# Two-layer hybrid diffusion step on one core: a new order around attention, and a mean-square path through ones and PSUM

**Trace summary.** The page is one execution under the profiler, slowest core; times in us unless marked ns, Lnnn a source line. Parts: engine busy times, 40 slices in busy tenths (PEclk is TensorE's granted clock), DMA queues, the critical chain, the costliest instruction groups (busy, mean ns, idle before and its releaser), DMA issues.

```text
span 3200.3 us, 59761 instructions
## 1 busy us (share of the span) xinstructions
PE 3041.0 (95%) x20172; PEld 2903.1 (91%) x20174; DVE 2355.4 (74%) x4251; ACT 1074.4 (34%) x1951; POOL 1267.1 (40%) x820
## 2 busy tenths in 40 slices
PE   4999989999999999999989999999999999999998
PEld 3999989899999999889989998898989999998898
DVE  6389653479988667998754995435889876589876
ACT  3333432335543222123333343333455322211232
POOL 0343322348840334445414332133588104344552
PEclk9999999999999999999989999999999999999999
DMA  6377622334673799999934775133357549999996
GB/s 230 130 231 251 220 86 75 110 100 163 235 264 125 287 353 360 367 360 416 390 137 157 246 251 165 60 118 99 119 171 280 199 146 348 366 353 367 384 412 255
DMA packets 163980, 750.88 MB, mean 235 GB/s; under 512 B 18064, under 2 KB 22544, under 8 KB 121872
## 3 DMA queue, kind: packets, MB, share of 16 engines
q1 hardware_dynamic: 119376, 467.98, 41.5%
q0 software_dynamic: 36864, 268.45, 21.5%
q10 hardware_dynamic: 7616, 12.98, 1.3%
HBM read 745.67 MB, written 3.67 MB: 234 GB/s over the span
## 4 chain that ended last, share of the span: by engine, by line
PE 66%; DVE 15%; issue 8%; DMA 4%; ACT 3%; POOL 2%; DVEq 1%; ACTq 0%; SPq 0%; POOLq 0%
PE bank L563 14%; PE bank L570 14%; PE bank L564 13%; PE bank L811 13%; DVE rowbuf L1667 3%; DMA raw<-panels 3%; DVE acc L1661 2%; PE bank L830 2%; PE bank L831 2%; PE bank L827 2%; ACT split_hi L405 2%; DVE split_lo L410 2%; POOL split_lo L410 2%; DVE hot L1715 1%; PE bank L803 1%
## 5 line engine op out<-in xcount | busy, mean ns | idle before, releaser
L563 PE MATMUL bank<-h_hi,split_hi 128*128 128x256 f32 (+1 forms) x3648 | 1063.4, 312 | 15.1 <-ACT split_hi L405 7.8
L410 POOL TENSOR_TENSOR split_lo<-raw,split_hi 128x1024 fp32r<-128x1024 f32 x254 | 683.9, 2696 | 946.8 <-ACT split_hi L405 945.4
L564 PE MATMUL bank<-h_lo,split_hi 128*128 128x256 f32 (+1 forms) x3648 | 1042.2, 307 | 0.0
L405 ACT ACTIVATE split_hi<-raw 128x1024 fp32r<-128x1024 f32 x512 | 543.0, 1061 | 1198.7 <-PE bank L570 939.3
L563 PEld LDWEIGHTS bank<-h_hi,split_hi 128*128 128x128 f32 x3648 | 697.6, 191 | 21.9 <-issue 8.9
L564 PEld LDWEIGHTS bank<-h_lo,split_hi 128*128 128x128 f32 x3648 | 697.5, 191 | 1.5
L410 DVE TENSOR_TENSOR split_lo<-raw,split_hi 128x1024 fp32r<-128x1024 f32 x258 | 326.9, 1267 | 441.1 <-ACT split_hi L405 440.8
L570 PE MATMUL bank<-h_hi,split_lo 128*128 128x256 f32 (+1 forms) x3648 | 601.5, 307 | 18.4 <-POOL split_lo L410 18.3
L811 PE MATMUL bank<-act_t,raw 128*128 (+1 forms) x2560 | 582.8, 381 | 0.0
L570 PEld LDWEIGHTS bank<-h_hi,split_lo 128*128 128x128 f32 x3648 | 545.6, 191 | 24.5 <-POOL split_lo L410 24.3
L811 PEld LDWEIGHTS bank<-act_t,raw 128*128 128x128 f32 x2560 | 475.9, 190 | 58.7
(11 more groups left out here) (204 smaller groups left out, 3508.7 us busy)
## 6 DMA issues: line engine op xcount, KB each, us to landing
raw<-panels SPq DMA_DIRECT2D x640, 512.0 KB, 4.0
mod_raw<-mod_panels SPq DMA_DIRECT2D x96, 512.0 KB, 4.3
act_t<-closing SPq DMA_DIRECT2D x32, 1024.0 KB, 8.9
raw<-closing SPq DMA_DIRECT2D x32, 1024.0 KB, 8.9
raw<-mod_panels SPq DMA_DIRECT2D x16, 512.0 KB, 3.4
bias<-bias_in ACTq DMA_DIRECT2D x16, 256.0 KB, 2.7
rowbuf<-rows,row_ring POOLq DMA_INDIRECT x256, 9.0
silu_c<-c_in SPq DMA_DIRECT2D x3, 1024.0 KB, 6.7
```

The source lines that it names most:

```text
L405: nc.scalar.activation(col(split_hi, s % 2, D), col(raw, slot, D), ACT.Copy).then_inc(hi_ready[s], 1)
L410: eng.tensor_tensor(col(split_lo, s % 2, D), col(raw, slot, D), col(split_hi, s % 2, D).bitcast(F32), ALU.subtract).then_inc(lo_ready[s], 1)
L563: mm(out, w_hi, rhs(rhs_hi, kk), start=(kk == 0), stop=False)
L564: mm(out, w_hi, rhs(rhs_lo, kk), start=False, stop=False)
```

**Old kernel.**

| what | us |
|---|---|
| median of three runs | 3196.34 |
| profiled execution, own time | 3202.11 |
| its span | 3200.3 |
| TensorE busy | 3041.0 (95%) |
| VectorE busy | 2355.4 (74%) |
| GpSimd busy | 1267.1 (40%) |
| ScalarE busy | 1074.4 (34%) |
| 395 to 486 us (attention, start of Fourier): TensorE busy | 80.17 of 91.00, granted clock 0.96 |
| 395 to 482 us: VectorE waits for GpSimd's masked bias (L1447) | 12.5 in 3 waits |
| 1602 to 1630 us (from layer 0 to layer 1): TensorE busy | 21.07 of 28.00, granted clock 0.73 |
| DMA rate over the span | 234 GB/s |

**Task.**

```python
def rmsnorm(x, g):
    y = xf * lax.rsqrt(jnp.mean(xf * xf, axis=-1, keepdims=True) + RMS_EPS)
    return (y * g.astype(jnp.float32)).astype(x.dtype)

def trunk_layer(x, mod, lp, attend):
    ...
    h = modulate(rmsnorm(x, g_mix), shift1, scale1)
    z = h @ w_in
    cb, cc, cx, q, k, v, f, gl = jnp.split(z, IN_SPLITS, axis=-1)
    y_conv = (cb * short_conv(cc * cx, conv_w)) @ w_conv_out
    ...
    y_att = attend(q, k, v) @ w_attn_out
    y_four = fourier_mix(f) @ w_four_out
    g = jax.nn.sigmoid(gl.astype(jnp.float32)).astype(x.dtype).reshape(B, S, N_BRANCH, D_MODEL)
    merged = g[:, :, 0] * y_conv + g[:, :, 1] * y_att + g[:, :, 2] * y_four
    x = x + gate1 * (merged @ w_o)
    h = modulate(rmsnorm(x, g_ffn), shift2, scale2)
    x = x + gate2 * peer_ffn(h, w_pq, sub_keys, peer_u, peer_v)
    return x, k, v
```

**Change tried.** The masks of heads 2 to 7 are added ahead of the panel splits of the same turn on GpSimd. In the last gate group VectorE defers one split and reads the scores of heads 0 and 1 first, and ScalarE defers one split until the exponentials of head 0. The loads of the Fourier table and the first biases, and the activation of the conditioning vectors, move behind ccx; the cache transfers move behind the first of the last two gate groups. At the start of a layer and at the end of the program, TensorE multiplies the squares by a whole tile of ones, so that the sums stand in all partitions; the root is taken of all 384 columns and the reciprocal is written into PSUM. The norm ahead of pq keeps its single columns, but spreads the reciprocals by broadcast weights and the identity. The second panel of a layer gets its low part from GpSimd instead of VectorE. The wait for `o_lo` moves from ahead of the first Fourier product to just ahead of the first write to the banks it guards.

```diff
     sq, o = place("sq", arena + 4 * TT * D, KT * T)
     hf, o = place("hf", o, KT * T)
-    ms, o = place("ms", o, 8)
-    rstd_diag, _ = place("rstd_diag", o, T)
-    root_of_mean, rstd_of = ms[:, 0:TT], ms[:, TT:2 * TT]
+    roots, o = place("roots", o, T)
+    rstd_of, _ = place("rstd_of", o, TT)
...
-        def add_squares(n, kk, b):
+        def add_squares(n, kk, b, n_is_mid=False):
 
             pe.wait_ge(squares, (n - 1) * KT + kk + 1)
-            for t in range(TT):
-                last = mm(bank[b][:, t:t + 1], col(sq, kk)[:, t * P:(t + 1) * P], ones[:, 0:1],
-                          start=(kk == 0 and t == 0), stop=(kk == KT - 1 and t == TT - 1))
+            if n_is_mid:
+                for t in range(TT):
+                    last = mm(bank[b][:, t:t + 1], col(sq, kk)[:, t * P:(t + 1) * P], ones[:, 0:1],
+                              start=(kk == 0 and t == 0), stop=(kk == KT - 1 and t == TT - 1))
+            else:
+                last = mm(bank[b][:, 0:T], ones[:, :], col(sq, kk), start=(kk == 0), stop=(kk == KT - 1))
             if kk == KT - 1:
                 last.then_inc(sums, 1)
 
-        def spread_rstd(n, b):
-
-            pe.wait_ge(diag_ready, n)
-            mm(bank[b + 1][:, 0:T], ones[:, :], rstd_diag[:, :], start=True, stop=True).then_inc(rstd_ready, 1)
+        def spread_rstd(l, b):
+
+            pe.wait_ge(rstd_of_ready, l + 1)
+            for t in range(TT):
+                last = mm(bank[b + 1][:, t * P:(t + 1) * P], rstd_of[:, t:t + 1].broadcast_to([P, P]), ident[:, :],
+                          start=True, stop=True)
+            last.then_inc(rstd_ready, 1)
...
@@ -625,7 +630,6 @@
         pe.wait_ge(consts_loaded, CONSTS * 16)
         for kk in range(KT):
             add_squares(1, kk, 2)
-        spread_rstd(1, 2)
         with pe.Fori(0, DEPTH) as l:
...
             pe.wait_ge(dft_loaded, (l + 1) * 16)
-            pe.wait_ge(o_lo, (l + 1) * HEADS)
             fourier_channels(0)
             for g in range(1, FG):
                 fourier_channels(g)
+                if g == 1:
+                    pe.wait_ge(o_lo, (l + 1) * HEADS)
                 fourier_tokens(g - 1)
...
@@ -746,10 +751,10 @@
             first_pair(l, "o", u_hi, u_lo, (mlo_ready, l * KT))
             for n in range(2, KT):
                 project(l, FIRST["o"] + n // SLOTS, n % SLOTS, u_hi, u_lo)
-                add_squares(2 * l + 2, n - 2, 4)
+                add_squares(2 * l + 2, n - 2, 4, n_is_mid=True)
             for n in (KT - 2, KT - 1):
-                add_squares(2 * l + 2, n, 4)
-            spread_rstd(2 * l + 2, 4)
+                add_squares(2 * l + 2, n, 4, n_is_mid=True)
+            spread_rstd(l, 4)
...
@@ -888,7 +893,6 @@
             last.then_inc(yt_ready, 1)
             for kk in range(KT):
                 add_squares(2 * l + 3, kk, 2)
-            spread_rstd(2 * l + 3, 2)
...
-        def root_of(n, b):
+        def root_of(n, b, cols):
             act.wait_ge(sums, n)
-            nc.scalar.activation(root_of_mean, bank[b][:, 0:TT], ACT.Sqrt, bias=eps, scale=1.0 / D).then_inc(root, 1)
+            nc.scalar.activation(roots[:, 0:cols], bank[b][:, 0:cols], ACT.Sqrt, bias=eps,
+                                 scale=1.0 / D).then_inc(root, 1)
...
         with act.Fori(0, DEPTH) as l:
-            root_of(2 * l + 1, 2)
             split_panel_hi(l, 0, 0)
+            root_of(2 * l + 1, 2, T)
             split_panel_hi(l, 0, 1)
             shift_input(l, 0)
-            act.dma_start(dft[:, :], dft_in).then_inc(dft_loaded, 16)
-            for h in range(2):
-                act.dma_start(col(bias, h, 2 * TS), bias_in[l * HEADS + h, :, :]).then_inc(bias_loaded[h], 16)
-            act.wait_ge(c_loaded, (l + 2) * 16)
-            nc.scalar.activation(silu_c[:, :], silu_c[:, :], ACT.Silu).then_inc(c_ready, 1)
...
                 group(l, local, store_cc)
 
+            act.dma_start(dft[:, :], dft_in).then_inc(dft_loaded, 16)
+            for h in range(2):
+                act.dma_start(col(bias, h, 2 * TS), bias_in[l * HEADS + h, :, :]).then_inc(bias_loaded[h], 16)
+            act.wait_ge(c_loaded, (l + 2) * 16)
+            nc.scalar.activation(silu_c[:, :], silu_c[:, :], ACT.Silu).then_inc(c_ready, 1)
...
             for first, turns, dst in ((0, 4, gate01), (4, 2, gate2)):
-                def gate_group(i):
+                def gate_group(i, last=False):
                     local = i + FIRST["gates"] + first
 
                     def store_gate(s):
                         out = product(l, local, s)
                         nc.scalar.activation(dst[:, bass.ds((i * SLOTS + s) * T, T)], out,
                                              ACT.Sigmoid).then_inc(bank_free[s], 1)
-                    group(l, local, store_gate)
+                    for s in range(SLOTS):
+                        if not (last and s == SLOTS - 1):
+                            split_panel_hi(l, *ahead(local, s))
+                        store_gate(s)
 
                 if first:
-                    for b in range(2):
-                        act.wait_ge(mod_used[b], (l + 1) * MOD_G * 2 + 1)
-                    for cache, src in ((kc, k_cache[l, :, :]), (vc, v_cache[l, :, :])):
-                        act.dma_start(cache[:, :], src).then_inc(kv_loaded, 16)
-                    wait_stored(act, l, "gates")
-                    act.dma_start(new_k[l, :, :, :], k.rearrange("p (h t) -> p h t", h=HEADS)[:, :, 0:TP]
-                                  ).then_inc(kv_out, 16)
                     for i in range(turns):
                         for h in (4 * i, 4 * i + 2):
                             act.wait_ge(vt_ready, l * HEADS + h + 1)
                             copy(col(v, h), bank[4 + h % 4][:, 0:T]).then_inc(vt_act, 1)
-                        gate_group(i)
+                        gate_group(i, last=(i == turns - 1))
+                        if i == 0:
+                            for b in range(2):
+                                act.wait_ge(mod_used[b], (l + 1) * MOD_G * 2 + 1)
+                            for cache, src in ((kc, k_cache[l, :, :]), (vc, v_cache[l, :, :])):
+                                act.dma_start(cache[:, :], src).then_inc(kv_loaded, 16)
+                            wait_stored(act, l, "gates")
+                            act.dma_start(new_k[l, :, :, :], k.rearrange("p (h t) -> p h t", h=HEADS)[:, :, 0:TP]
+                                          ).then_inc(kv_out, 16)
                 else:
                     with act.Fori(0, turns) as i:
                         gate_group(i)
...
-
-            act.wait_ge(vt_act, l * 4 + 4)
-            act.wait_ge(vt_dve, l * 4 + 4)
-            act.dma_start(new_v[l, :, :, :], v.rearrange("p (h t) -> p h t", h=HEADS)[:, :, 0:DH]
-                          ).then_inc(kv_out, 16)
...
             def exps(h):
...
             exps(0)
+            split_panel_hi(l, *ahead(FIRST["gates"] + COUNT["gates"] - 1, SLOTS - 1))
+            act.wait_ge(vt_act, l * 4 + 4)
+            act.wait_ge(vt_dve, l * 4 + 4)
+            act.dma_start(new_v[l, :, :, :], v.rearrange("p (h t) -> p h t", h=HEADS)[:, :, 0:DH]
+                          ).then_inc(kv_out, 16)
...
@@ -1179,7 +1189,7 @@
             for kk in range(KT):
                 act.wait_ge(x_updated, l * KT + kk + 2)
                 square(kk)
-        root_of(2 * DEPTH + 1, 2)
...
         with pool.Fori(0, DEPTH) as l:
             split_panel_lo(pool, l, 0, 0)
+            split_panel_lo(pool, l, 0, 1)
             with pool.Fori(FIRST["ccx"], FIRST["cb"]) as i:
...
             for h in range(HEADS):
+                if h + 2 < HEADS:
+                    add_mask(h + 2)
                 if h % 2 == 0:
                     split_panel_lo(pool, l, *ahead(FIRST["conv_out"] + h // SLOTS, h % SLOTS))
-                if h + 2 < HEADS:
-                    add_mask(h + 2)
...
-        def norm(n, b):
+        def norm(n):
 
             dve.wait_ge(root, n)
-            order.step(V.reciprocal(rstd_of, root_of_mean))
-            for t in range(TT):
-                last = V.tensor_scalar(rstd_diag[:, t * P:(t + 1) * P], ident[:, :], rstd_of[:, t:t + 1], None, ALU.mult)
-            last.then_inc(diag_ready, 1)
-
-        def modulate(l, half, b):
-
-            rstd = bank[b + 1]
-            dve.wait_ge(rstd_ready, 2 * l + half + 1)
+            order.step(V.reciprocal(bank[3][:, 0:T], roots[:, :]))
+
+        def norm_mid(l):
+
+            dve.wait_ge(root, 2 * l + 2)
+            V.reciprocal(rstd_of[:, :], roots[:, 0:TT]).then_inc(rstd_of_ready, 1)
+            dve.wait_ge(rstd_ready, l + 1)
+
+        def modulate(l, half, rstd):
...
         with dve.Fori(0, DEPTH) as l:
             layer = order.enter(l, 0, LAYER_STEPS)
             add_bias(l, SHIFT1 * KT, 2 * KT)
             make_gain(l, 0)
-            norm(2 * l + 1, 2)
-            split_panel_lo(dve, l, 0, 1)
-            modulate(l, 0, 2)
+            norm(2 * l + 1)
```

(24 more changed lines are left out.)

**Effect.** Run time went down by 1.4%.

The kernel after takes 3152.4 us, the median of four runs (3151.03 to 3158.28), against 3196.57 us before (3192.16 to 3200.68): ratio 0.9856, 95% interval 0.9837 to 0.9874, which is 44.2 us faster. The forecast was 3169 us and a range down to 3159.

A forecast was written before the change was run, and what follows sets the result against it. TensorE is busy for 95% of the span, so only its stops and short serial passages between stages can give time back. Attention 16 plus norms 12.6 minus 1.6 gives 27 us: 3169 us predicted, range 3159 to 3184.

The forecast's parts named there:

- the deduction for GpSimd's extra split: GpSimd's added panel split, running beside VectorE, may take back 1 to 2 us; 1.6 us was subtracted in the sum.
- Masks: Attention, even heads: adding masks ahead of GpSimd's panel splits takes back about 8 of 11.7 us of TensorE stops.
- First head: Attention's first head: the order exps, scores(1), normalize(0) leaves roughly 1.8 of 3.7 us stopped per layer, 4 us gained.
- Leading splits: TensorE's waits for leading panel splits: cache transfers behind the first gate group free ScalarE, about 4 of 7.8 us.
- Norms: Wider squares, no diagonal: boundary gains 5.5 us, program end 4, start 1.5, two middle norms 0.8 each; together 12.6.
- The way to slower: Later cache loads land late for scores(0), TensorE stands some 13 us per layer: about 3204 us; chance of slower 0.04.

**Why the kernel gained 44 us where 27 were forecast.**

**The main cause: TensorE's stops in attention went whole, and so did the low clock behind some of them.** The two attention stages are 28.1 us shorter: 19.4 us are idle time of TensorE and 8.7 are the same products running faster, at a granted clock of 1.00 in place of 0.96 and 0.94. The forecast counted 12 us there, all of it idle time. The largest part comes from the order of GpSimd's masks. With the masks put back behind the panel splits, and nothing else, the kernel took 3172.35 us, 20.0 more than the 3152.4 of the kernel after. VectorE then waits 4.2 us for the masks of heads 2, 4 and 6, TensorE stops 1.9 to 2.0 us, six times in all (11.7 us), and behind three of the six stops the products run at a lower clock: 0.66 in the 5 us slice around one, with 4.1 and 2.4 us more busy time in the two layers. Ten products that nothing reads, put into each stop of that kernel, brought the granted clock to 1.00 and made the attention stages 5.0 us shorter by the traces, though TensorE did more. So an idle TensorE, and not the order of the masks as such, made the products slow. The Trainium skill, "TensorE: Matmul & The Clock Gate", section "What's actually happening", puts it as a throttled default that activity releases, with 1.2 and 2.4 GHz as the two levels. The trace agrees with two levels: a pair of 256-column products takes 1.06 us where the clock is low and 0.60 where it is full, which it also is behind the other three stops.

Counted by the traces, the forecast of 27 us was short by 10.1 us for the order of the masks, 5.0 for the stop at the first head and 5.8 for the loads and the activation that moved behind ccx and had no term. It was too high by 1.2 us for the cache transfers and by 3.5 for the norms (11.0 after the deduction for GpSimd's extra split, 7.5 found). Together these are 16.2 of the 17.2 us between 27 and 44.2.

**Masks: right mechanism, term too small.** The forecast read the chain correctly (split, mask, scores, transposed probabilities, TensorE) and took back 8 of the 11.7 us. In the kernel after none of these stops is left: the whole 11.7 went, and 6.5 of clock with it. The term of 8 measured 20.0 by medians and 18.1 by traces. The profile before already had the hint: from 395 to 486 us TensorE's granted clock was 0.96, and it stood in the table beside a stage whose gain was summed from idle time alone.

**First head: the wait was misread.** The forecast took the 3.7 us stop for a wait on the chain of exponentials and normalized probabilities, to be halved by the new order. In the kernel before (start us, us, engine, line, operation, and in brackets the idle time before it and what released it):

```profile
402.60 1.06 ACT L405 ACTIVATE split_hi<-raw 128x1024 fp32r<-128x1024 f32 x1 [2.79 <-PE bank L570]
403.68 1.22 DVE L410 TENSOR_TENSOR split_lo<-raw,split_hi 128x1024 fp32r<-128x1024 f32 x1 [8.57 <-ACT split_hi L405]
...
406.22 0.49 PE L654 MATMUL bank<-qkvf 128*128 128x128 f32 x2 [3.73 <-DVE prob L1452]
```

L654 is the first product of scores(1), the scores of head 1, which can't write its banks until VectorE has read the scores of head 0 (L1452). VectorE was still held by a low split, whose leading split ScalarE can write only when TensorE is done with the last gate panel. Reading the scores ahead of that split removes the wait whole. In its place is a wait of 0.9 us ahead of the transposes. With the old start of attention alone the kernel took 3163.19 us, 10.8 more than after (9.0 by the traces), where 4 had been forecast.

**Leading splits: two of four stops were left out, and they were the dearer ones.** Of four stops of TensorE for ScalarE's leading split, 7.8 us, the forecast gave 4 to the cache transfers and nothing to the other two. Those stood at the start of ccx, behind the load of ScalarE's table (1.28 us) and an activation of 2048 columns (1.91 us) in ScalarE's order. With that block put back the kernel took 7.2 us more (5.8 by the traces); with the cache transfers put back 1.6 us more (2.8). The diff moves the block, and the forecast gave it no term.

**Norms: 12.6 us forecast less 1.6, 6.4 measured; this step missed downwards.** With all norms as before, the kernel took 3158.79 us, 6.4 more than after (7.5 by the traces). The products of the squares fell from 8.05 to 5.46 us as forecast. The wrong term was the reciprocal: root and reciprocal of 384 columns were to add 0.7 us together, and the reciprocal alone takes 2.56 us, against 0.18 for three columns, three times (start, boundary, end). A plain product of two 384-column tiles, one of them in PSUM, takes VectorE 0.55 us in this kernel, so the time isn't that of streaming 384 columns; whether writing to PSUM adds to it was not tried. The Trainium skill, "VectorE: DVE Perf Modes", section "First, the fixed hardware budget", has the reciprocal run on iterative divide operations with a repeat count of 8. The 2.56 us, nearly five times a product, are in line with that and don't prove it. At the boundary ScalarE's 1.06 us split, now ahead of the root, comes on top, as ScalarE reaches it only 2.33 us after its last square. From the last sum to the first scaled x the new path is 0.8 us longer than the old one (5.5 against 4.7), despite the missing diagonal, product and VectorE split. From kernel to kernel the norm at the boundary gained 1.8 us, where 5.5 were forecast, and the norm at the end 2.1 and not 4. That layer 1 gained 3.6 us more just behind its norm, from the moved block, brings the sum near the forecast by luck. What became of the 1.6 us deducted for GpSimd's extra split was not measured by itself.

**The way to slower** was that the key and value caches, loaded later, would land late for the scores of head 0. They didn't: in the kernel after no stop stands between the gate panels and the scores.

**What to carry to other kernels.**

Where one engine is busy for 95% of the span, list each of its stops with the instruction that stopped, by its line, and give every stop of a row to a cause before the sum is made; a moved block on a feeding engine (a table load, an activation, DMA issues) needs a term of its own. Price a TensorE stop as its length, and add that the products behind it may run at the lower clock: here 5.8 us of stops cost 9.9 us in one layer and 8.2 in the other. Before a narrow operation is widened to save a broadcast, find a row for that very operation: here 384 columns of reciprocal took 14 times as long as three.

**What was not expected of the hardware.**

- Products added into stops of about 2 us made the attention stages 3.3 and 1.7 us shorter. The granted clock of a stage rose from 0.96 to 1.00 with 30 products more in it.
- Equal stops don't cost the same: of six stops of 1.9 to 2.0 us three were followed by a lower clock, two in layer 0 (4.1 us more busy time) and one in layer 1 (2.4).
- A reciprocal of 128 x 384 f32 from SBUF into PSUM took 2.56 us in all three places.
- The same 48 single-column products took 8.05 us in the kernel before and 9.18 us with the old norms put into the kernel after, at granted clocks of 0.66 and 0.58.
